# A part of the query weights loaded ahead of two ring blocks, and a gate block multiplied one key block sooner, in a hybrid attention and retrieval layer

## The chip, the cores and the metric

The kernel runs on all 8 cores of one Trainium2 chip. Cores 0 to 3 are one die, cores 4 to 7 the other. Each core runs the same program on its own 32 of the 256 latent tokens and reads all the weights for itself; no core waits for another. The metric is the device time of the slowest core in microseconds (us), so a gain counts only where the core that ends last has it. A profile is one execution, seen on the slowest of its cores; the trace holds all eight.

## The reference

One layer over 256 latent tokens and 256 context tokens, width 1024:

```
mod = silu(c) @ w_ada + b_ada            # 6 parts: shift, scale, gate, twice
h   = modulate(rmsnorm(x), sh1, sc1)
q, k, v = split(h @ w_in)                # neighbourhood heads and differential heads
y   = concat(neighbourhood_attention, differential_attention) @ w_out
x1  = x + gt1 * rmsnorm(y)
h2  = modulate(rmsnorm(x1), sh2, sc2)
s   = (h2 @ peer_wq) . peer_keys         # product keys, top 16 of 16 x 16 per head
out = x1 + gt2 * rmsnorm(sum of 16 x 8 gated experts, rows of peer_u and peer_v)
```

`w_ada` is 24 MB, `peer_wq` 8 MB, and each core gathers the expert rows that its tokens choose. All is float32.

## The kernel before

The program is written out by hand for each engine, with semaphores between them. What orders the work around the change:

**The SyncE queue** (SP) issues nearly all loads. Its instructions run in order, and a wait on a semaphore holds back all loads written behind it. The transfers it issues queue up in turn: each is spread over the core's 16 DMA engines.

**The ring for `w_ada`.** The 24 pieces of `w_ada` (1 MB each, two to a block, twelve blocks) go through `ada`, a ring of four pieces. `load_ada(first, last)` issues pieces in order; piece n waits until the multiplication has used up piece n - 4, which it reads from `ada_used`. Blocks 0 to 3 are scale and shift for the first norm, `GT1` = 4 and 5 the first gate, `SC2` = 6 and 7 and `SH2` = 8 and 9 the second scale and shift, `GT2` = 10 and 11 the last gate. `ada_block(b, bank)` on TensorE multiplies pieces 2b and 2b + 1.

**Places in SBUF used twice.** `place2` first holds `wqa`, the weights of the queries; later its first half holds the query, score and probability tiles, and the whole of it the first half of `peer_wq` (`wq[0]`). `load_wq(1)` fills the second half of `place2` (2 MB). It needs only that the multiplication with `wqa` is over (`q_done`). `load_wq(0)` needs the first half and waits for `ph_done`. `place13` holds key weights, then `wo` and `wv`, later the keys and `xq` (this core's own rows of x).

**TensorE in order** (`Lnnn` are lines of the kernel): the keys in `keys_unit` (L959 to L961), the queries (L1031, `q_done`), `keys_block(4)`, `ada_block(4)`, `keys_block(5)`, the scores 0 and 1 (L1021), `late_columns(4)` (L933), `keys_block(6)`, `ada_block(5)`, `keys_block(7)`, `late_columns(5)`, the other scores, the transposes, `ada_block(6)`, the probabilities times h (L1089, `ph_done`), times `wv` (L1100, `att_done`), `ada_block(7)`, times `wo` (L1115), then the normalisation of y (L1121), which waits for ScalarE. ScalarE, in its own order, first copies `xq` (L501) and then half of y (L504). Then blocks 8 and 9, `h2`, `peer_wq` (L1138), the top 16 on VectorE, and 32 rounds of gathers by GpSimd (L386) with a dot product (L868) and a product (L1164) each.

Of the kernel before, what the change touches and what calls it, by code (L numbers as in the profile page):

```python
# [12 lines left out]
P = 128  # L13
# [21 lines left out]
NQ = T // NCORES  # L35
# [15 lines left out]
UNITS = 2 * NC  # L51
KRING = 4
GT1, SC2, SH2, GT2 = 4, 6, 8, 10
# [32 lines left out]
def program(nc, x_d, xq_d, c_d, cst_d, rotq_d, tab_d, mask_d, gain_d, b_d, bias_d, ada_d, wk_d, wqa_d, wv_d, wo_d, wq_d, keys_d,  # L86
# [7 lines left out]
    with whole:  # L94
        def on(name, shape, dt=f32, stack=whole):
            return stack.enter_context(nc.sbuf_tensor(name, shape, dt))

        def sem(name):
            return whole.enter_context(nc.semaphore(name))
# [12 lines left out]
        wo = place13[:, 0:NC * D].rearrange("p (c n) -> p c n", c=NC)  # L112
        wv = place13[:, NC * D:].rearrange("p (c n) -> p c n", c=NC)
# [27 lines left out]
        with ExitStack() as early:  # L141
            wk_hi = on("wk_hi", [P, KRING, 4, P], f32r, early)
        g2m = on("g2m", [P, D])
# [57 lines left out]
        wo_loaded = [sem(f"wo_loaded{k}") for k in range(2)]  # L201
# [8 lines left out]
        zeroed, gg1_zeroed, g2m_zeroed, pad_zeroed, silu_done, brow_ready = map(  # L210
            sem, ["zeroed", "gg1_zeroed", "g2m_zeroed", "pad_zeroed", "silu_done", "brow_ready"])
# [6 lines left out]
        k_units, kctx_copied, kmul_done, k_roped, kn_copied = map(  # L218
            sem, ["k_units", "kctx_copied", "kmul_done", "k_roped", "kn_copied"])
# [39 lines left out]
        def units_of(b):  # L259

            return 5 + b if b < 4 else 2 * b + 2

        def late_bank(b):

            return (3, 2) if b <= SC2 else (2, 3) if b == SH2 + 1 else (6, 7)
# [7 lines left out]
        @block.sync  # L273
        def _(sp):
            def load_ada(first, last):
                for n in range(first, last):
                    if n >= RING:

                        sp.wait_ge(ada_used, n - RING + 1)
                    sp.dma_start(ada[:, n % RING, :, :], ada_d[n]).then_inc(ada_loaded[n % RING], 16)  # L280

            for t in range(TILES):
                sp.dma_start(xN[:, t, :], x_d[:, t, :]).then_inc(x_loaded[t], 16)
            def load_wk(k):
                sp.dma_start(wk[:, 2 * k:2 * k + 2, :, :].rearrange("p u c n -> p (u c n)"),
                             wk_d[k]).then_inc(wk_loaded[k], 16)

            load_ada(0, 4)
            load_wk(0)
            load_ada(4, 6)  # L290
            load_wk(1)
            load_ada(6, 2 * GT1)
            load_wk(2)
            load_wk(3)
            sp.dma_start(tab[0:HD // 2, 0:R_MASK], tab_d).then_inc(tab_loaded, 16)
            sp.dma_start(tab[:, R_MASK:R_END], mask_d).then_inc(mask_loaded, 16)
            for k in range(2):
                sp.dma_start(wqa[:, 4 * k:4 * k + 4, :], wqa_d[:, 4 * k:4 * k + 4, :]).then_inc(wqa_loaded[k], 16)
            for k in range(4, UNITS // 2):
                load_wk(k)  # L300
            load_ada(2 * GT1, 2 * SC2)
            sp.dma_start(bias[:, :, 0:NWIN], bias_d).then_inc(bias_loaded, 16)

            sp.wait_ge(k_units, units_of(3))
            sp.dma_start(wo[:, 0:4, :], wo_d[:, 0:4, :]).then_inc(wo_loaded[0], 16)
            load_ada(2 * SC2, 2 * SH2)
            sp.wait_ge(k_units, UNITS)
            sp.wait_ge(g2m_zeroed, 1)
            sp.dma_start(g2m[0:P:NQ, :], gain_d[1]).then_inc(g2_loaded, 16)
            sp.dma_start(wv, wv_d).then_inc(wv_loaded, 16)  # L310
            sp.dma_start(wo[:, 4:8, :], wo_d[:, 4:8, :]).then_inc(wo_loaded[1], 16)
            load_ada(2 * SH2, 2 * SH2 + 2)


            def load_wq(k):
                sp.dma_start(wq[k // 2][:, 2 * (k % 2):2 * (k % 2) + 2, :],
                             wq_d[k // 2, :, 2 * (k % 2):2 * (k % 2) + 2, :]).then_inc(wq_loaded[k], 16)

            sp.wait_ge(q_done, 1)
            load_wq(1)  # L320
            sp.wait_ge(ph_done, NC)
            load_wq(0)

            sp.wait_ge(att_done, 1)
            sp.dma_start(xq[0:NQ, :], xq_d).then_inc(xq_loaded, 16)
            load_ada(2 * SH2 + 2, 2 * GT2)
            load_wq(2)
            load_wq(3)
            sp.dma_start(keys, keys_d).then_inc(keys_loaded, 16)

            sp.wait_ge(h2_ready, 2)
            sp.dma_start(g2m[0:P:NQ, :], gain_d[2]).then_inc(g3_loaded, 16)
            load_ada(2 * GT2, 2 * ADA_BLOCKS)
            sp.wait_ge(out_ready, 1)
            sp.dma_start(out_d, fo[:, :]).then_inc(out_stored, 16)
            sp.wait_ge(out_stored, 16)
# [554 lines left out]
        def _(pe):  # L891
# [4 lines left out]
            def ada_block(b, bank):  # L896

                for half in range(2):
                    n = 2 * b + half
                    pe.wait_ge(ada_loaded[n % RING], 16 * (n // RING + 1))  # L900
                    for g in range(4):
                        c = 4 * half + g
                        last = mm(PB[bank][groups[g], :], cS[:, c, :], ada[:, n % RING, g, :],  # L903
                                  start=(half == 0), stop=(half == 1))
                    last.then_inc(ada_used, 1)
                    if half == 0 and b >= GT1:

                        k = b - GT1
                        for g in range(REP):
                            part = slice(P * g, P * (g + 1))  # L910
                            mm(PB[bank][groups[g], part], ident[0:8, k:k + 1].to_broadcast([8, NQ]),
                               brow[:, part], start=False, stop=False)
# [10 lines left out]
            def late_columns(b):  # L923

                if SH2 <= b < GT2:
                    pe.wait_ge(sh2_rows_ready, b - SH2 + 1)
                else:
                    pe.wait_ge(rows_ready, b + 1 if b < SH2 else b - 1)
                if GT1 < b <= SH2:
                    pe.wait_ge(late_ready, b - GT1)  # L930
                elif b > GT2:
                    pe.wait_ge(late_ready, b - GT1 - 2)
                mm(PB[late_bank(b)[1]][:, :], lat, rows[:, b % 2, :], start=True, stop=True).then_inc(bc_done, 1)  # L933
# [5 lines left out]
            def keys_unit(u):  # L939


                b, half = (u % 4, u // 4) if u < 8 else (u // 2, u % 2)
                bank = b if b < 4 else b % 2
                if u == 0:
                    pe.wait_ge(xT_copied, NC)
                elif b >= 4 and half == 0:
                    if b < 6:
                        pe.wait_ge(kmul_done, 1)
                    else:
                        pe.wait_ge(kn_copied, b - 5)  # L950
                n = LC if b < 4 else NKEYS
                pe.wait_ge(wk_hi_ready, u + 1)
                pe.wait_ge(wk_lo_ready, u + 1)
                for e in range(4):
                    c = 4 * half + e
                    if b == 0:
                        pe.wait_ge(h_hi_ready, c + 1)
                        pe.wait_ge(h_lo_ready, c + 1)
                    mm(PB[bank][:, 0:n], wk_hi[:, u % KRING, e, :], h_hi[:, c, 0:n], start=(c == 0), stop=False)  # L959
                    mm(PB[bank][:, 0:n], wk_hi[:, u % KRING, e, :], h_lo[:, c, 0:n], start=False, stop=False)  # L960
                    last = mm(PB[bank][:, 0:n], wk_lo[:, u, e, :], h_hi[:, c, 0:n], start=False,  # L961
                              stop=(c == NC - 1))
                last.then_inc(k_units, 1)

            def keys_block(b):
                keys_unit(2 * b)
                keys_unit(2 * b + 1)
# [79 lines left out]
            scores(0)  # L1047
            scores(1)
            late_columns(GT1)
            keys_block(6)  # L1050
            ada_block(GT1 + 1, late_bank(GT1)[0])
            keys_block(7)
            late_columns(GT1 + 1)

# [244 lines left out]
```

## Time and profile before

| | |
|---|---|
| device time, three runs | 282.34, 282.4, 283.24 us; median 282.4 us |
| span of the profiled execution, slowest core (core 6) | 282.3 us |
| spans of the eight cores | 278.7 to 282.3 us |
| DMA: bytes of core 6, mean rate over the span | 87.94 MB, 312 GB/s |
| busy share of the span | TensorE 63%, VectorE 44%, ScalarE 22%, GpSimd 19% |

The span reaches from the first to the last instruction on a core. The profiled execution's own time is not listed apart from its span: the span is 0.1 us under the median of the runs. Times within the trace are us from the span's start. The share of DMA is that of the 16 engines that were moving packets; in a short stretch it can stand above 1, since a packet is counted whole. A landing time is from issue to the semaphore that says all of it has arrived.

### The profile page before, as it was taken

How to read it: one execution, taken by the hardware profiler on the slowest of the kernel's cores; microseconds unless marked ns; L12 is line 12 of the kernel's file. 1: busy time of each engine (PE TensorE's matmuls, PEld its weight loads, DVE VectorE, ACT ScalarE, POOL GpSimd, SP SyncE). 2: the span in 40 equal slices, each digit the busy share in tenths (PEclk: the TensorE clock that was granted, in tenths of full speed). 3: DMA queues.
4: the chain of work that ended last, by engine and by line, in shares of the span. 5: the costliest groups of instructions: out<-in, count | busy, mean ns of one | idle time of the engine just before them, and what ended most of it. 6: DMA issues, size and time to landing. Idle time of an engine off the chain costs nothing.

```text
span 282.3 us, 3445 instructions; the slowest of 8 cores (278.7 to 282.3 us)
## 1 busy us (share of the span) xinstructions
PE 177.0 (63%) x1318; PEld 89.4 (32%) x1318; DVE 123.8 (44%) x311; ACT 60.7 (22%) x142; POOL 54.6 (19%) x60
## 2 busy tenths in 40 slices
PE   0049699899999989999178930018847434333333
PEld 0005466686767856672022210001111000000011
DVE  0041641747352332103116059981399454454452
ACT  2523711553240340100245030020011000000000
POOL 2010400505000100000001007751067652000000
PEclk9999989999999999999959985555775555555555
DMA  6999999999996999999999998999999999999960
GB/s 137 270 351 333 334 325 347 327 335 327 320 317 240 341 297 337 305 354 316 313 362 327 345 317 299 297 309 347 334 330 353 337 331 345 346 341 339 322 233 19
DMA packets 12423, 87.94 MB, mean 312 GB/s; under 512 B 1924, under 2 KB 2212, under 8 KB 4088
## 3 DMA queue, kind: packets, MB, share of 16 engines
q1 hardware_dynamic: 7296, 53.99, 58.2%
q0 software_dynamic: 4752, 33.56, 35.1%
q10 hardware_dynamic: 360, 0.19, 0.3%
q8 instruction: 10, 0.16, 0.2%
q14 instruction: 5, 0.04, 0.0%
HBM read 87.59 MB, written 0.13 MB: 311 GB/s over the span
## 4 chain that ended last, share of the span: by engine, by line
PE 38%; DMA 23%; issue 22%; DVE 9%; ACT 3%; POOL 2%; SPq 1%; POOLq 0%; DVEq 0%; ACTq 0%
DMA ada<-in_ada 10%; DMA place<-in_uv,expert 9%; PE PB L1089 6%; PE PB L903 6%; PE PB L959 4%; DMA place<-in_xq 4%; PE PB L960 4%; PE PB L961 4%; PE PB L1138 3%; PE PB L1021 2%; PE PB L1121 1%; PE PB L1100 1%; PE PB L933 1%; PE PB L1031 1%; POOL place L353 1%
## 5 line engine op out<-in xcount | busy, mean ns | idle before, releaser
L1164 PE MATMUL PB<-place,bias 128*32 128x256 f32 x256 | 33.0, 608 | 65.6 <-DVE bias L859 64.6
L868 DVE CUSTOM_DVE_ANT_0 place<-place,kT 128x1024 f32<-128x1024 f32 x32 | 39.2, 1226 | 29.6 <-DMA place<-in_uv,expert 29.4
L903 PE MATMUL PB<-ada,cS 128*32 128x512 f32 x192 | 31.4, 740 | 21.2 <-DMA ada<-in_ada 21.2
L386 POOL DMA_INDIRECT place<-in_uv,expert x31 | 34.8, 1122 | 44.4 <-issue 19.5
L1164 PEld LDWEIGHTS PB<-place,bias 128*32 128x32 f32 x256 | 7.4, 138 | 90.5 <-issue 90.5
L959 PE MATMUL PB<-h_hi,wk_hi 128*128 128x512 f32 (+1 forms) x64 | 24.3, 380 | 1.0 <-DVE h_lo L589 1.0
L550 ACT ACTIVATE gelu<-dots 128x1 f32<-128x1 f32 x32 | 6.5, 203 | 82.6 <-DVE dots L868 81.4
L960 PE MATMUL PB<-h_lo,wk_hi 128*128 128x512 f32 (+1 forms) x64 | 23.1, 361 | 0.0
L961 PE MATMUL PB<-h_hi,wk_lo 128*128 128x512 f32 (+1 forms) x64 | 23.0, 359 | 0.0
L344 POOL TENSOR_TENSOR arms<-stat,mhalf 128x1 f32<-128x1 f32 x4 | 2.2, 556 | 98.4 <-DVE stat L561 98.4
L1089 PE MATMUL PB<-place 128*128 128x384 f32 (+1 forms) x64 | 17.7, 435 | 0.0
L903 PEld LDWEIGHTS PB<-ada,cS 128*32 128x32 f32 x192 | 4.7, 120 | 32.6 <-issue 24.5
L959 PEld LDWEIGHTS PB<-h_hi,wk_hi 128*128 128x128 f32 x64 | 12.2, 190 | 6.6 <-issue 3.5
L353 POOL TENSOR_SCALAR place<-place,g1c,modc 128x256 f32<-128x256 f32 x8 | 7.1, 894 | 31.2 <-DVE g1c L615 31.2
L1089 PEld LDWEIGHTS PB<-place 128*128 128x128 f32 x64 | 10.8, 190 | 7.1 <-issue 1.3
L960 PEld LDWEIGHTS PB<-h_lo,wk_hi 128*128 128x128 f32 x64 | 12.2, 190 | 1.3 <-issue 0.2
L961 PEld LDWEIGHTS PB<-h_hi,wk_lo 128*128 128x128 f32 x64 | 12.1, 190 | 1.4
L595 DVE TENSOR_TENSOR wk_lo<-place,wk_hi 128x512 fp32r<-128x512 f32 x16 | 11.4, 752 | 1.6 <-ACT wk_hi L432 1.6
L432 ACT CAST wk_hi<-place 128x512 fp32r<-128x512 f32 x16 | 9.3, 620 | 10.6 <-DMA place<-in_wk 10.6
L933 PE MATMUL PB<-rows,rep 128*128 128x512 f32 x16 | 9.4, 680 | 1.6 <-DVE rows L582 1.6
L859 DVE TENSOR_SCALAR bias<-rep,gelu,gate 128x32 f32<-128x32 f32 x32 | 9.5, 298 | 0.4 <-ACT gelu L550 0.3
L584 DVE COPY rows<-PB 128x512 f32<-128x512 f32 x4 | 2.8, 692 | 15.0 <-PE PB L903 15.0
(175 smaller groups left out, 215.5 us busy)
## 6 DMA issues: line engine op xcount, KB each, us to landing
ada<-in_ada SPq DMA_DIRECT2D x24, 1024.0 KB, 14.9
place<-in_wq SPq DMA_DIRECT2D x4, 2048.0 KB, 23.7
place<-in_wk SPq DMA_DIRECT2D x8, 512.0 KB, 25.4
place<-in_wqa SPq DMA_DIRECT2D x2, 2048.0 KB, 24.6
place<-in_wo SPq DMA_DIRECT2D x2, 2048.0 KB, 21.8
place<-in_wv SPq DMA_DIRECT2D x1, 4096.0 KB, 16.4
place<-in_x SPq DMA_DIRECT2D x4, 512.0 KB, 9.4
place<-in_keys SPq DMA_DIRECT2D x1, 1024.0 KB, 28.1
```

The lines of the kernel that those rows point to most:

```text
L353: nc.gpsimd.tensor_scalar(hT[:, c, 0:CTX], hT[:, c, 0:CTX], g1c[:, c, 1:2], shift(c, 1), ALU.mult, ALU.add).then_inc(hc_ready, 1)
L386: nc.gpsimd.indirect_dma_start(out=gather_buffer(s % GBUF), out_offset=None, in_=uv_d[:, :], in_offset=bass.IndirectOffsetOnAxis(ap=expert ...
L595: v.tensor_tensor(wk_lo[:, u, :, :], wk[:, u, :, :], wk_hi[:, u % KRING, :, :].bitcast(f32), ALU.subtract).then_inc(wk_lo_ready, 1)
L859: v.tensor_scalar(wS[:, s % 4, :], rep[:, 0:NQ], gelu[:, s:s + 1], gates[:, s:s + 1], ALU.mult, ALU.mult).then_inc(w_ready, 1)
L868: v.tensor_tensor_reduce(products, gather_buffer(s % GBUF)[:, 0:D], h2, 1.0, 0.0, ALU.mult, ALU.add, accum_out=dots[:, s:s + 1]).then_inc( ...
L903: last = mm(PB[bank][groups[g], :], cS[:, c, :], ada[:, n % RING, g, :], start=(half == 0), stop=(half == 1))
L933: mm(PB[late_bank(b)[1]][:, :], lat, rows[:, b % 2, :], start=True, stop=True).then_inc(bc_done, 1)
L959: mm(PB[bank][:, 0:n], wk_hi[:, u % KRING, e, :], h_hi[:, c, 0:n], start=(c == 0), stop=False)
L960: mm(PB[bank][:, 0:n], wk_hi[:, u % KRING, e, :], h_lo[:, c, 0:n], start=False, stop=False)
L961: last = mm(PB[bank][:, 0:n], wk_lo[:, u, e, :], h_hi[:, c, 0:n], start=False, stop=(c == NC - 1))
L1089: last = mm(out[:, 0:n], hN[:, t, c * P:(c + 1) * P], PT[:, t, 0:n], start=(t == 0), stop=(t == 2))
L1164: last = mm(PB[4][groups[g], 0:T], wS[:, s % 4, :], gather_buffer(s % GBUF)[:, D + T * g:D + T * (g + 1)], start=(s == 0), stop=(s == SLOT ...
```

## The change

Two edits. On SyncE, the four pieces of `load_ada(2 * SC2, 2 * SH2)` (12 to 15) are cut in two and two: between them stands now the wait for `q_done` and `load_wq(1)`, which stood behind pieces 16 and 17 before. On TensorE, `ada_block(GT1 + 1)` changes places with `keys_block(6)`. No other instruction is added, removed or changed.

```diff
             sp.dma_start(wo[:, 0:4, :], wo_d[:, 0:4, :]).then_inc(wo_loaded[0], 16)
-            load_ada(2 * SC2, 2 * SH2)
+            load_ada(2 * SC2, 2 * SC2 + 2)
+            def load_wq(k):
+                sp.dma_start(wq[k // 2][:, 2 * (k % 2):2 * (k % 2) + 2, :],
+                             wq_d[k // 2, :, 2 * (k % 2):2 * (k % 2) + 2, :]).then_inc(wq_loaded[k], 16)
+            sp.wait_ge(q_done, 1)
+            load_wq(1)
+            load_ada(2 * SC2 + 2, 2 * SH2)
             sp.wait_ge(k_units, UNITS)
             sp.wait_ge(g2m_zeroed, 1)
             sp.dma_start(g2m[0:P:NQ, :], gain_d[1]).then_inc(g2_loaded, 16)
             sp.dma_start(wv, wv_d).then_inc(wv_loaded, 16)
             sp.dma_start(wo[:, 4:8, :], wo_d[:, 4:8, :]).then_inc(wo_loaded[1], 16)
             load_ada(2 * SH2, 2 * SH2 + 2)
-            def load_wq(k):
-                sp.dma_start(wq[k // 2][:, 2 * (k % 2):2 * (k % 2) + 2, :],
-                             wq_d[k // 2, :, 2 * (k % 2):2 * (k % 2) + 2, :]).then_inc(wq_loaded[k], 16)
-            sp.wait_ge(q_done, 1)
-            load_wq(1)
             sp.wait_ge(ph_done, NC)
             load_wq(0)
...
             scores(1)
             late_columns(GT1)
+            ada_block(GT1 + 1, late_bank(GT1)[0])
             keys_block(6)
-            ada_block(GT1 + 1, late_bank(GT1)[0])
             keys_block(7)
```

## Rows read from the trace of the kernel before

**Rows 1.** Spans and granted TensorE clock of the cores.

```profile
core 0: 279.0 us, clock 0.794
...
core 3: 281.9 us, clock 0.792
core 4: 281.7 us, clock 0.798
...
core 6: 282.3 us, clock 0.791
```

**Rows 2.** The page of core 6: DMA busy in 40 slices, in tenths.

```profile
DMA  6999999999996999999999998999999999999960
```

**Rows 3.** Core 6, chain that ended last, in time: start, us, what.

```profile
82.65 0.86 PE PB L933 x2
...
87.35 0.99 PE PB L903 x8
...
109.91 0.86 PE PB L933 x2
...
123.72 3.71 PE PB L1100 x192
127.45 11.70 DMA place<-in_xq
```

**Rows 4.** Core 6, SyncE's issues in time: start, length, line, transfer, count.

```profile
40.51 9.11 SPq L280 DMA_DIRECT2D ada<-in_ada  x4
...
65.05 0.33 SPq L305 DMA_DIRECT2D place<-in_wo  x1
73.71 16.37 SPq L280 DMA_DIRECT2D ada<-in_ada  x4
...
95.51 0.39 SPq L310 DMA_DIRECT2D place<-in_wv  x1
...
105.83 18.25 SPq L316 DMA_DIRECT2D place<-in_wq  x2
```

**Rows 5.** Core 6, us to landing: wo's first half; pieces 11, 12, 15; wv; wo's second.

```profile
place<-in_wo SPq DMA_DIRECT2D x1, 2048.0 KB, 20.6
...
ada<-in_ada SPq DMA_DIRECT2D x1, 1024.0 KB, 32.3
...
ada<-in_ada SPq DMA_DIRECT2D x1, 1024.0 KB, 14.7
...
ada<-in_ada SPq DMA_DIRECT2D x1, 1024.0 KB, 8.3
...
place<-in_wv SPq DMA_DIRECT2D x1, 4096.0 KB, 16.4
...
place<-in_wo SPq DMA_DIRECT2D x1, 2048.0 KB, 23.1
```

**Rows 6.** Core 6, stretches: engines' busy us, then PEclk, DMA share, GB/s.

```profile
82.00:98.00 16.00, 16.00 (x102) 12.07 (x101) 5.64 (x13) 3.73 (x9) 0.95 (x1) 1.00 0.90 310
98.00:112.00 14.00, 13.10 (x80) 8.03 (x79) 4.28 (x8) 4.00 (x10) 0.00 (x0) 1.00 0.92 301
112.00:136.00 24.00, 22.66 (x295) 12.44 (x293) 5.28 (x13) 1.90 (x5) 0.55 (x1) 1.00 1.00 324
```

**Rows 7.** Core 4, the same view.

```profile
60.00:82.00 22.00, 21.93 (x165) 14.85 (x164) 13.60 (x28) 8.25 (x17) 5.18 (x6) 1.00 1.01 334
82.00:98.00 16.00, 16.00 (x108) 12.52 (x107) 5.48 (x12) 3.40 (x8) 0.95 (x1) 1.00 0.99 311
112.00:136.00 24.00, 21.28 (x291) 11.68 (x289) 4.89 (x13) 1.89 (x5) 0.55 (x1) 1.00 0.98 321
```

**Rows 8.** Core 5, the same view.

```profile
82.00:98.00 16.00, 16.00 (x107) 12.53 (x106) 5.47 (x12) 3.40 (x8) 0.95 (x1) 1.00 0.93 295
```

**Rows 9.** Core 3, the same view.

```profile
82.00:98.00 16.00, 16.00 (x102) 12.14 (x101) 5.91 (x12) 3.90 (x10) 0.95 (x1) 1.00 0.82 285
```

**Rows 10.** Core 0, chain that ended last: the wait for xq.

```profile
125.93 10.48 DMA place<-in_xq
```

## The prediction

> **What bounds the kernel now.** I read the page's slices first. The DMA engines are 90% busy or more in 35 of the 40 slices of 7.06 us; the first and the last two apart, the low one is slice 12 (counted from 0), from 84.7 to 91.8 us, with 6 tenths; slice 24 has 8 [rows 2]. So the kernel is a queue of transfers, and idle time of that queue is what there is to win.
>
> Next, the chain that ended last. Around the change it runs over TensorE up to the product with `wv` (from 123.72, 3.71 us). Then, for 11.70 us from 127.45, it waits for `xq`, a load of 128 KB, and goes on through ScalarE's copies to the normalisation of y [rows 3]. A transfer that small does not take 11.70 us; it stands behind what SyncE issued before it. At that place the end is set by when the queue has worked off its bytes, not by TensorE, and a TensorE that arrives a little sooner or later at 127.45 changes nothing.
>
> Third, SyncE's issues. Pieces 12 to 15 go out in one row of 16.37 us from 73.71 [rows 4]: 12 and 13 wait for the two halves of block 4, but 14 and 15 for those of block 5, whose first half is multiplied at 87.35 [rows 3]. Nothing else may be issued meanwhile. The last of the four goes out at about 89.8 (73.71 + 16.37, less the 0.33 us that an issue takes). Piece 12 landed 14.7 us after its issue, at 88.4, piece 13 shortly behind it: the queue ran dry. Piece 15 landed 8.3 us after its issue, at 98.1: it had little ahead of it [rows 4, 5].
>
> Last, the stretches by core. From 82 to 98 us core 6 kept its DMA engines 0.90 busy, core 3 0.82, but core 4, which ends 0.6 us before core 6, 0.99 [rows 1, 6, 7, 9]. The hole is not the same everywhere, and the slowest core counts.
>
> **The change part by part.** *Moving `load_wq(1)`.* It removes 2 MiB from behind pieces 16 and 17 (issued at 105.83 [rows 4]) and puts it behind piece 13, at about 75.4 (73.71, half a block of 0.99, two issues of 0.33 [rows 3, 4]). Its wait, on the end of the queries, is for something past by then: these stood ahead of block 4 on TensorE, and piece 12 was already waiting for block 4. What is queued behind that wait on SyncE is pieces 14 and 15, which wait longer anyway. Cost of the wait: 0; of the issue 0.33 us, hidden behind those waits. No byte is added.
>
> *Moving block 5 before `keys_block(6)`.* TensorE does the same work in another order; block 5 starts where the broadcast before it ends, at 83.51 (82.65 + 0.86) instead of 87.35 [rows 3], so pieces 14 and 15 are issued 3.8 us sooner. The cover: `keys_block(6)` ends where block 5 ended, `keys_block(7)` starts where it did. It costs something only if block 5's own weights are late. Piece 11 was issued at 49.3 (40.51 + 9.11 less 0.33) and landed 32.3 us later, at 81.6 [rows 4, 5]; its new use comes no sooner than 84.5 (83.51 and a half block of 0.99), 2.9 us later. Without that cover TensorE would reach 127.45 later by what is lacking, still behind the 11.70 us for `xq`.
>
> *What the hole is worth on core 6.* From the landing of `wo`'s first half, at 85.65 (65.05 + 20.6), to that of `xq`, at 139.15 (127.45 + 11.70), the queue moved pieces 12 to 15, `wv`, the rest of `wo`, pieces 16 and 17, `load_wq(1)` and `load_wq(0)` and `xq`: 4 + 4 + 2 + 2 + 2 + 2 + 0.13 MiB, 16.9 MB [rows 3 to 5]. It took 53.5 us. At the 324 GB/s of the unbroken stretch from 112 to 136 [rows 6] it would take 52.2 us. The hole is worth 1.3 us. Bounds: below, the bytes that 82 to 98 lacks against that rate, (324 - 310) x 16 / 324 = 0.7 us; above, all of the engines' idle time, 0.10 x 16 + 0.08 x 14 = 2.7 us [rows 6]. I take 1.3, which counts exactly the bytes ahead of `xq`.
>
> *What is late next.* All that was behind piece 13 now has 2 MiB more ahead of it, 6.5 us at 324 GB/s, less the 1.3 us won: 5.2 us. `wv` lands at 117.1 instead of 111.9 (95.51 + 16.4); it is wanted at 123.72. `wo`'s second half lands at 124.2 instead of 119.0; its product comes after 127.4. Piece 15 lands at 103.3; block 7 comes after 127.4. The gain row for `g2m`, issued just ahead of `wv`, lands at about 103.3; it is wanted for the broadcast at 109.91, one step of VectorE before it, so 6 us less that step are left [rows 3 to 5]. No wait takes the place of the one removed. Behind `xq` nothing changes but the clock on the wall: the loads of the rest of `peer_wq`, the keys and the last pieces are issued by events of the same chain, and the DMA engines stay busy to the end [rows 2]. That a sooner `xq` is a sooner end is seen on core 0: `xq` landed there at 136.4, 2.7 us before core 6, and it ended 3.3 us before core 6 [rows 1, 3, 10].
>
> *The other cores.* Core 3: 0.18 x 16 = 2.9 us of idle at most, so about 279.0 to 281.0. Core 4: idle 0.01 x 16 = 0.2 us, but by bytes (321 - 311) x 16 / 321 = 0.5 us; above, if its partner's 0.07 x 16 = 1.1 us came to it too, 1.3 us [rows 7 to 9]. I take 0.6, near the bytes: 281.1. Core 6: 282.3 - 1.3 = 281.0. So core 4 and core 6 end together, at 281.1, and with the 0.1 us between span and median the device time is **281.2 us**.
>
> **A rule against it.** Row first: while its neighbours' queues stood still, core 4's did not, and it ran at 311 GB/s from 82 to 98, below its 334 from 60 to 82 [rows 7]. It took no profit from the others' hole. The Trainium skill, "HBM Reference", section "Specifications (TRN2)", says that the two cores of a pair share one memory domain's bandwidth, and that a core streaming alone goes well above its share. By that rule a hole of one core would be given to its partner, to fill it would take that back, and the sum would be no gain, 282.4 us; by the row it stays 281.2. Core 4's row speaks against it, but core 4 and its partner (core 5, 0.93 busy) had a small hole only. It is the first rival.
>
> **The rivals.** *The hole is no loss, or the last core has none* (within 0.3%). Core 4 gains only its 0.2 us of idle time and ends at 281.5, or what its neighbours now draw in the hole is taken from it and it stays at 281.7 or above; device time 281.6 to 282.8. For it: 0.99 busy [rows 7]. Against it: its rate did not rise when theirs fell.
>
> *All idle time comes back* (faster). If the low rates from 98 to 112 (0.92 busy on core 6) are the hole's after-effect, core 6 gains 2.7 us and core 3 up to 2.9; with core 4 gaining its 1.3, the device time is 279.7 to 280.5. Against it: nothing waits to be issued there but `wv` and `wo`, already queued.
>
> *The rate falls when nobody pauses* (slower). Place: the DMA queue from 82 to 139. Core 4, the one without a hole, ran at 311 GB/s. If core 6 ran so over its 16.9 MB, it would need 54.4 us instead of 53.5 and end 0.9 us later, 283.3 us. It decides from 316 GB/s (16.9 MB in 53.5 us) downwards. Against it: 112 to 136 had no pause either on any of the cores shown, at 321 to 324 GB/s [rows 6, 7].
>
> **How the numbers follow.** What can be told from no change here is about 0.3%, 0.85 us. The forecast (280.5 to 281.5) has a chance of 0.45, all idle time back 0.18: faster 0.63. No loss or core 4 without gain: 0.27, same. The falling rate, and whatever else goes wrong with it: 0.10, slower. The range of 8 in 10 leaves out the far end of "all idle time" and the slower case with the last of "same": 279.8 to 282.6 us.
>
> **What would show it.** Right: slice 12 of DMA no longer low; `load_wq(1)` issued near 75.4 and pieces 14 and 15 near 84 to 86; piece 15, `wv` and the second half of `wo` landing some 5 us later, with no wait of TensorE for them; `xq` landing at about 137.8 on core 6, 10.4 us from its issue instead of 11.7, and the normalisation of y as much sooner. Wrong: TensorE waits for `ada` in block 5 or for `wv` at L1100; or the hole is filled and `xq` lands no sooner, with the rate from 98 to 136 lower than before; or `xq` lands sooner and the gathers start no sooner, since something behind it was the limit.

## The result, and the profile after

The change made the kernel faster, by more than the range allowed: 279.26 us (median of 4 runs, 278.29 to 280.59) against 282.69 us for the kernel before (4 runs), a ratio of 0.9886 with a 95% interval of 0.9856 to 0.9915. Forecast were 281.2 us and 279.8 to 282.6. Two repetitions gave 0.9896 [0.9864, 0.9928] and 0.9868 [0.9839, 0.9897]. In the kernel after, all lines behind SyncE's program stand one further down (its L904 is L903 of before).

The page's slices of DMA, on core 2, the slowest of this execution:

```profile
DMA  6999999999999999999999996999999999999970
```

The low slice 12 of [rows 2] is gone. A low one stands at slice 24, where the gathers start (at 166.2 us on this core; as the mean of the cores at 163.2 to 164.5 in three traces of the changed kernel, 166.9 and 168.6 in two of the kernel before).

Core 6, SyncE's issues (start, length, line, transfer, count), against [rows 4]:

```profile
39.09 10.29 SPq L280 DMA_DIRECT2D ada<-in_ada  x4
...
63.86 0.33 SPq L305 DMA_DIRECT2D place<-in_wo  x1
72.52 1.68 SPq L280 DMA_DIRECT2D ada<-in_ada  x2
74.24 0.74 SPq L310 DMA_DIRECT2D place<-in_wq  x1
83.38 1.67 SPq L280 DMA_DIRECT2D ada<-in_ada  x2
...
94.33 0.39 SPq L319 DMA_DIRECT2D place<-in_wv  x1
```

Where one row of 16.37 us stood, the load of the query weights now goes out at 74.24 and pieces 14 and 15 from 83.38 on. This core runs 1.2 to 1.4 us ahead of the other trace from the first of these issues on, so landings are compared by their length.

Core 6, from issue to landing, against [rows 5]: the first half of `wo`, piece 15, `wv`, the second half of `wo`.

```profile
place<-in_wo SPq DMA_DIRECT2D x1, 2048.0 KB, 20.4
...
ada<-in_ada SPq DMA_DIRECT2D x1, 1024.0 KB, 17.4
...
place<-in_wv SPq DMA_DIRECT2D x1, 4096.0 KB, 20.2
...
place<-in_wo SPq DMA_DIRECT2D x1, 2048.0 KB, 26.0
```

`wv` took 20.2 us instead of 16.4, `wo` 26.0 instead of 23.1: less than the 5.2 us that I had added to each. Nothing on TensorE waits for them.

Core 6, the chain that ended last (start, us, what), against [rows 3]:

```profile
122.54 3.71 PE PB L1101 x192
126.27 8.45 DMA place<-in_xq
```

`xq` now lands 8.45 us after its issue instead of 11.70. Forecast were 10.4.

Cores 6 and 4 by stretch (engines' busy us, PEclk, DMA share, GB/s), against [rows 6, 7]. Core 6:

```profile
82.00:98.00 16.00, 16.00 (x106) 12.49 (x106) 5.39 (x13) 3.40 (x8) 0.95 (x1) 1.00 1.00 349
98.00:112.00 14.00, 13.11 (x78) 7.83 (x77) 4.00 (x8) 3.53 (x8) 0.00 (x0) 1.00 1.02 349
112.00:136.00 24.00, 21.48 (x292) 11.79 (x290) 5.08 (x13) 3.14 (x7) 0.55 (x1) 1.00 0.95 320
```

Core 4:

```profile
82.00:98.00 16.00, 16.00 (x105) 12.35 (x104) 5.50 (x12) 3.40 (x8) 0.95 (x1) 1.00 0.99 343
```

Here is what I had mis-sized. From 82 to 112 the queue, when it does not run dry, moves 349 GB/s, not 324; the 324 that I took as its pace came from 112 to 136, and that stretch runs at 320 after the change too. And core 4, the one "without a hole", rose from 311 to 343 GB/s at the same share of 0.99.

**Measures for all the runs.** The *leg* is the time from the landing of `wo`'s first half to that of `xq`. *Idle* is 30 us x (1 - DMA share from 82 to 112). The last two columns are the *span* and the idle time in the whole of it: the span less the time of all packets, shared out over the 16 engines. All but the ratio are means of the eight cores, and come from one profiled execution for each trace.

| kernel | idle, us | leg, us | ratio of device time, 95% interval | span, us | idle in it, us |
|---|---|---|---|---|---|
| before, two traces | 2.6, 2.4 | 53.7, 53.4 | 1 | 280.5, 276.7 | 15.6, 16.4 |
| changed, three traces | 0 | 50.2, 50.2, 50.3 | 0.9886, 0.9896, 0.9868 | 275.4, 273.9, 273.9 | 13.8, 13.1, 13.7 |
| SyncE edit alone | 0 | 50.0 | 0.9888 [0.9857, 0.9919] | 273.2 | 12.9 |
| TensorE edit alone | 2.7 | 53.0 | 0.9994 [0.9970, 1.0017] | 276.7 | 16.3 |
| pause made longer | 6.1 | 57.6 | 1.0171 [1.0137, 1.0205] | 281.7 | 20.9 |
| load behind piece 15, both edits | 0 | 50.0 | 0.9902 [0.9880, 0.9924] | 274.1 | 13.7 |
| load behind piece 15, alone | 1.1 | 51.7 | 0.9978 [0.9955, 1.0001] | 275.4 | 14.8 |
| load left out | 2.1 | 49.0 | 0.9849 [0.9814, 0.9884] | 272.4 | 17.1 |
| `xq` ahead of `load_wq(0)` | 0 | (45.1) | 0.9955 [0.9935, 0.9975] | 275.8 | 15.0 |
| `xq` between two halves of it | 0 | (47.0) | 0.9819 [0.9782, 0.9855] | 272.8 | 12.6 |

In the last two the leg has other bytes ahead of `xq`. Span less idle time, the time for which the engines are busy, is 260.2 to 260.8 us in the second trace of before and in every kernel of an experiment that loads the same bytes; only the first trace of before (264.8) and that of the changed kernel (261.6) lie above. So these spans differ by the idle time of the queue, wherever in the span it lies, one us for one; the leg tells only where it lay.

### The profile page after: what moved, and what is told of

Its sections match the earlier page's. It is cut to its first block, busy times and chain, and to the rows that moved or that the text cites. A ratio compares the mean times of both kernels' runs of the same rounds, so it can differ in the third digit from the quotient of the medians.

```text
span 277.9 us, 3445 instructions; the slowest of 8 cores (271.5 to 277.9 us)
## 1 busy us (share of the span) xinstructions
PE 173.7 (63%) x1318; PEld 89.1 (32%) x1318; DVE 124.1 (45%) x311; ACT 60.6 (22%) x142; POOL 54.7 (20%) x60
## 4 chain that ended last, share of the span: by engine, by line
PE 41%; DMA 27%; issue 21%; DVE 4%; ACT 3%; POOL 2%; SPq 1%; POOLq 0%; DVEq 0%; ACTq 0%
DMA place<-in_uv,expert 13%; DMA ada<-in_ada 10%; PE PB L904 7%; PE PB L1090 6%; PE PB L960 4%; PE PB L962 4%; PE PB L961 4%; DMA place<-in_xq 4%; PE PB L1139 3%; PE PB L934 2%; PE PB L1022 2%; PE PB L1122 1%; PE PB L1101 1%; PE PB L1032 1%; POOL place L354 1%
## 5 line engine op out<-in xcount | busy, mean ns | idle before, releaser
L1165 PE MATMUL PB<-place,bias 128*32 128x256 f32 x256 | 33.6, 618 | 67.5 <-DVE bias L860 43.3
L387 POOL DMA_INDIRECT place<-in_uv,expert x31 | 34.0, 1098 | 45.7 <-issue 18.3
L904 PE MATMUL PB<-ada,cS 128*32 128x512 f32 x192 | 28.6, 682 | 19.6 <-DMA ada<-in_ada 19.6
L960 PE MATMUL PB<-h_hi,wk_hi 128*128 128x512 f32 (+1 forms) x64 | 23.6, 369 | 0.9 <-DVE h_lo L590 0.9
L904 PEld LDWEIGHTS PB<-ada,cS 128*32 128x32 f32 x192 | 4.6, 116 | 30.7 <-issue 24.9
L934 PE MATMUL PB<-rows,rep 128*128 128x512 f32 x16 | 8.4, 618 | 1.6 <-DVE rows L583 1.6
L562 DVE TENSOR_SCALAR stat<-stat 128x1 f32<-128x1 f32 (+1 forms) x4 | 0.6, 158 | 19.0 <-ACT place L412 13.2
```

What stands on the lines that cost most here:

```text
L387: nc.gpsimd.indirect_dma_start(out=gather_buffer(s % GBUF), out_offset=None, in_=uv_d[:, :], in_offset=bass.IndirectOffsetOnAxis(ap=expert ...
L1165: last = mm(PB[4][groups[g], 0:T], wS[:, s % 4, :], gather_buffer(s % GBUF)[:, D + T * g:D + T * (g + 1)], start=(s == 0), stop=(s == SLOT ...
```

## The experiments

**Both edits again** (twice).

> The changed kernel once more, as the measure for the others. Two theories. Idle: the time won is the idle time of the DMA engines from 82 to 112 us, all of it (mean of the cores about 2.8 us), and nothing else. Rate: the idle time is only a part; after a pause the queue is shallow and moves its bytes slower for some 30 us, although its engines count as busy. Both expect of this run: ratio about 0.988, and the leg of the queue from the landing of the first half of wo to that of xq (mean of eight cores; 53.7 us before) about 50.2 us.

> The changed kernel on the same chip, as the measure for the run beside it: ratio 0.987 to 0.991, the leg from the landing of the first half of wo to that of xq 50 to 50.5 us.

Measured: 278.98 against 282.09 us, and 278.78 against 282.22; leg 50.2 and 50.3. The effect stands on other executions: the mean of all cores' spans fell from 277.1 to 274.4 and from 277.2 to 274.1 us, the slowest from 280.1 to 277.0 and from 280.4 to 276.8.

**Each edit alone.** First SyncE's, with TensorE's order as before:

```diff
             late_columns(GT1)
-            ada_block(GT1 + 1, late_bank(GT1)[0])
             keys_block(6)
+            ada_block(GT1 + 1, late_bank(GT1)[0])
             keys_block(7)
```

> Only the SyncE edit: load_wq(1) ahead of pieces 14 and 15; block 5 stays behind keys_block(6). Pieces 14 and 15 go out near 88.5 and 89.8 as before, but the 2 MiB cover the time up to about 97. Both theories: no pause from 82 to 98, the leg within 0.5 us of that of both edits (50.2), ratio 0.987 to 0.990. If the moved block has a worth of its own, the leg stays above 51.

Measured: 0.9888, leg 50.0. It is the whole gain. Then TensorE's edit alone, on the SyncE order of before:

> Only the TensorE edit: block 5 ahead of keys_block(6); load_wq(1) stays behind piece 17. Pieces 14 and 15 go out near 84.5 and 86 and follow piece 13 without a pause, to about 96 or 97; wv goes out at 95.5. Idle theory: next to no idle time is left, leg 50.3 to 51, ratio 0.988 to 0.991. Rate theory: the queue never holds more than 2 MiB from 88 to 95, leg 52 to 53, ratio 0.994 to 0.998.

Measured: 0.9994, leg 53.0. The leg is what the rate theory had expected (the ratio lies outside what either had), but the idle theory had been given a wrong number: the pause had not closed, it had moved. Core 6 of this run, by stretch:

```profile
84.00:88.00 4.00, 4.00 (x27) 3.16 (x24) 1.79 (x3) 0.00 (x0) 0.00 (x0) 1.00 1.01 363
88.00:92.00 4.00, 4.00 (x27) 4.00 (x26) 0.00 (x0) 0.45 (x1) 0.00 (x0) 1.00 0.99 356
92.00:96.00 4.00, 4.00 (x24) 3.05 (x23) 1.40 (x3) 1.04 (x2) 0.95 (x1) 1.00 0.25 104
```

and SyncE's issues on it:

```profile
72.80 12.53 SPq L280 DMA_DIRECT2D ada<-in_ada  x4
93.94 0.62 SPq L309 DMA_DIRECT2D g2m<-in_gn  x1
94.61 0.39 SPq L310 DMA_DIRECT2D place<-in_wv  x1
```

With pieces 14 and 15 out 4 us sooner, the queue is full until 92 and then dry until `wv` goes out at 94.61: SyncE issues nothing from 85.3 to 93.9. The idle time is 2.7 us as in the kernel before (2.6). The rate while busy is no lower than elsewhere (363 and 356 GB/s at a share near 1). So in these stretches the rate theory has nothing left to explain, and the same bytes with the same idle time gave the same time.

**The pause made longer.**

```diff
-            load_ada(2 * SC2, 2 * SH2)
+            load_ada(2 * SC2, 2 * SC2 + 2)
             sp.wait_ge(k_units, UNITS)
+            load_ada(2 * SC2 + 2, 2 * SH2)
```

> The kernel before, with pieces 14 and 15 issued behind the wait for the last keys, at about 95 instead of 88.5 and 89.8: the pause is made longer by the issue order alone, no byte is added. Idle theory: the leg grows by the idle time added, some 4 us, to 57 to 58, and the device time by as much, ratio 1.013 to 1.016. Rate theory: it grows by more than 1.3 times the added idle time. If xq is not what the end hangs on, the device time grows by less than half of the leg.

Measured: 1.0171; the leg 57.6. Core 6, by stretch:

```profile
88.00:92.00 4.00, 4.00 (x24) 3.47 (x23) 0.00 (x0) 0.45 (x1) 0.80 (x1) 1.00 0.03 12
92.00:96.00 4.00, 4.00 (x26) 3.26 (x25) 2.60 (x4) 1.72 (x4) 0.15 (x1) 1.00 0.63 197
```

The queue all but stands still for four microseconds. Idle time rose by 3.5 us against the first trace of before (6.1 - 2.6), the leg by 3.9, the device time by 4.6 us (286.66 - 282.09): the idle theory's line, a little steeper.

**The load behind pieces 14 and 15**, with both edits and without TensorE's:

```diff
-            sp.wait_ge(q_done, 1)
-            load_wq(1)
             load_ada(2 * SC2 + 2, 2 * SH2)
+            sp.wait_ge(q_done, 1)
+            load_wq(1)
```

> Both edits, but load_wq(1) stands behind pieces 14 and 15, still ahead of the wait for the last keys. Two theories, of what the place of the load has to do with it. Dry queue: only that the queue does not run dry counts. Pieces 14 and 15 go out near 84 and 85, the load at 86, and it covers the time until wv goes out at 95: the leg from the landing of the first half of wo to that of xq is 50 to 50.5 us, ratio 0.988 to 0.991. Place: the load must stand ahead of the pieces that wait; leg above 51.5, ratio 0.993 or more.

> Only load_wq(1) is moved, and to behind pieces 14 and 15, with block 5 left behind keys_block(6). Dry queue: the pieces go out at 88.5 and 89.8 as before, so the pause from 85 to 91 stays; the load comes behind it at 90 and covers nothing but the shallow stretch from 95 on. Leg 52.8 to 53.7, ratio 0.996 to 1.0. Place theory: the same, since the load is not ahead of them. If the load earns its gain merely by going out sooner than wv, the leg is 50 to 51.

Measured: 0.9902 and leg 50.0 with the block moved; 0.9978 and 51.7 without. So the load's place ahead of the waiting pieces is not what counts. With the block moved, pieces 14 and 15 keep the queue fed until the load takes over, and there is no idle time. With the block unmoved the pause from 85 to 91 comes first and cannot be filled afterwards; only the later shallow part is (1.1 us idle of 2.6). Its leg came out a microsecond better than I had expected, 1.7 to 2.0 us shorter than before. The device time fell by less, 0.6 us by the ratio: the profiled execution (280.42 us) was one of the fastest of its kernel (median 281.07).

**The load left out.** The loads of the second quarter of `peer_wq` and the wait for it are gone, so the product at L1138 reads what stands in that place.

```diff
             load_ada(2 * SH2, 2 * SH2 + 2)
...
-            sp.wait_ge(q_done, 1)
-            load_wq(1)
...
             for c in range(NC):
-                pe.wait_ge(wq_loaded[c // 2], 16)
+                if c // 2 != 1:
+                    pe.wait_ge(wq_loaded[c // 2], 16)
```

> The kernel before without load_wq(1) at all: a quarter of the weights of the product at L1138 is not loaded and the product reads what stands in that place. 2 MiB less in the leg, the pause as before. If the leg is the queue's, it falls by the price of 2 MiB, 6.2 us at 337 GB/s, to 47.5; the change took 3.5 of these 6.2 us. If TensorE's path to xq is what counts, it falls by less than 3. The device time falls by about as much as the leg, ratio 0.978 to 0.982, unless the wait for the rest of the loads takes it back.

Measured: 277.7 us, ratio 0.9849, a smaller gain than expected; the leg 49.0, 4.7 us less than before instead of 6.2. With 2 MiB less behind it the queue ran dry again ahead of `ph_done` (mean share 0.63 from 118 to 124). Not to load these 2 MiB at all is worth 4.3 us of device time; to load them in the pause is worth 3.1 to 3.4. Without them the engines are busy for 5.1 us less over the span (255.2 against 260.3), but idle for 0.7 us more; so the 4.3 us are less than what the transfer costs, and the pause takes up about three of its 5.1 us.

**`xq` ahead of `load_wq(0)`**, on the changed kernel. If the end hung on `xq` alone, this would be the better order.

```diff
-            sp.wait_ge(ph_done, NC)
-            load_wq(0)
             sp.wait_ge(att_done, 1)
             sp.dma_start(xq[0:NQ, :], xq_d).then_inc(xq_loaded, 16)
+            sp.wait_ge(ph_done, NC)
+            load_wq(0)
```

> Both edits, and xq issued ahead of load_wq(0) (which then goes out at att_done, 4 us later than now). xq lands near 128.5 to 129.5 instead of 133 to 134. If the end hangs on xq alone, it comes 4 to 5 us sooner than with both edits: ratio about 0.973. If the bytes of the queue are the end's limit behind it, as I expect, the product at L1138 waits for the rest of peer_wq, which lands no sooner: 1 to 2 us sooner, ratio 0.982 to 0.986. If the queue runs dry before xq goes out, nothing is won: 0.989 or above.

Measured: 0.9955, worse than the changed kernel and than I had expected, though `xq` landed at 128.1 instead of 133.2 (means of the cores). The slices of DMA, and TensorE on the slowest core (start, us, line, what, idle before and who ended it):

```profile
DMA  7999999999999999973999999999999999999970
```

```profile
141.51 1.06 PE L903 MATMUL PB<-ada,cS 128*32 128x512 f32 x8 [2.92 <-DMA ada<-in_ada]
...
144.74 1.93 PE L903 MATMUL PB<-ada,cS 128*32 128x512 f32 x8 [1.81 <-DMA ada<-in_ada]
```

The queue ran dry at slices 17 and 18 (118 to 132 us), since what fed it there had been `load_wq(0)`, and everything behind, pieces 18 and 19 first, came later. The gathers start at 163.3 (mean of the cores), no sooner than in the changed kernel, and the idle time of the span is 15.0 us instead of 13.1 to 13.7. It is the same loss at another place.

**`xq` between two halves of `load_wq(0)`**: sooner, with the queue kept fed.

```diff
             sp.wait_ge(ph_done, NC)
-            load_wq(0)
+            sp.dma_start(wq[0][:, 0:1, :], wq_d[0, :, 0:1, :]).then_inc(wq_loaded[0], 16)
             sp.wait_ge(att_done, 1)
             sp.dma_start(xq[0:NQ, :], xq_d).then_inc(xq_loaded, 16)
+            sp.dma_start(wq[0][:, 1:2, :], wq_d[0, :, 1:2, :]).then_inc(wq_loaded[0], 16)
...
-                pe.wait_ge(wq_loaded[c // 2], 16)
+                pe.wait_ge(wq_loaded[c // 2], 32 if c < 2 else 16)
```

> Both edits, load_wq(0) cut in two halves of 1 MiB, and xq issued between them: the first half keeps the queue fed from 122 to 126, the second goes out behind xq. xq lands near 131 instead of 133.5. Dry queue: no idle time is added from 112 to 136 (about 0.975 busy, as with both edits), and the end comes sooner by what the chain gains and the loads behind it allow, 1 to 2.5 us against both edits: ratio 0.981 to 0.986. If the bytes alone set the end, xq is worth nothing: ratio as with both edits, 0.988 to 0.990.

Measured: 276.96 us, ratio 0.9819 [0.9782, 0.9855], beside 0.9868 for the changed kernel on the same chip: the fastest version of this study, though the two intervals overlap a little. `xq` landed at 129.7 (mean) instead of 133.0. The queue was 0.956 busy from 112 to 136 (changed kernel 0.973), and 0.99 instead of 0.86 from 164 to 172, ahead of the gathers: they start sooner (at 160.2 instead of 163.2), into a pause that was still there.

**The kernel before, a second trace.**

> The kernel before once more, for a second trace: in the runs beside the experiments its mean of the eight spans is 277.1 us and the slowest span 280.1, in the trace read ahead of the prediction 280.5 and 282.3. If that trace was of a long execution, the leg from the landing of the first half of wo to that of xq is some 53 us here instead of 53.7, with 2.5 us of idle time from 82 to 112 as there. If the pause is as long but the leg is 52 or less, the 3.5 us that the changed kernel's leg lacks are partly that execution's.

Measured: leg 53.4, idle 2.4 us, spans 273.0 to 280.7. So the leg is no accident of the first execution. The span is: the engines were busy for 264.8 us there and for 260.3 here, for the same bytes, so the trace that the prediction read was of an execution with a slower pace. Core 4 of this trace:

```profile
82.00:98.00 16.00, 16.00 (x97) 11.52 (x96) 5.97 (x13) 3.05 (x7) 0.95 (x1) 1.00 0.73 252
...
88.00:92.00 4.00, 4.00 (x35) 1.91 (x34) 0.69 (x1) 0.45 (x1) 0.00 (x0) 1.00 0.37 53
```

The core that had no hole in [rows 7] has a large one here, and the longest leg of this trace (56.1 us). Which core has the hole changes from one execution to the next.

## Why the prediction was wrong, by its own steps

**What bounds the kernel: right.** The queue of transfers does, around the change, and the spans of all these kernels differ by its idle time. The added pause cost 4.6 us, the removed one gave 3.1 to 3.4, and all kernels without a pause from 82 to 112 and with the old order behind it lie within 0.9868 to 0.9902.

**Which of the two edits does it: half right.** I gave the moved block no price of its own, and it has none: alone it moves the pause, on core 6 from 86 to 92 (share of DMA 0.84, 0.39 and 0.72 in steps of 2 us) to 92 to 96, where SyncE waits for the last keys; beside the load it adds nothing that the runs can tell. But I had not seen that second place where SyncE issues nothing, and my expectation for that run had the pause closed.

**What the hole is worth on core 6: wrong, the step that failed.** The term was 1.3 us; the two traces give 53.5 - 50.5 = 3.0 us on core 6 (85.65 to 139.15 before; 84.26 to 134.72 after) and 3.2 to 3.5 as the mean of the cores. I had divided the leg's bytes by the rate of the next stretch (324 GB/s), as if that were the pace of an unbroken queue. Its own pace is 16.9 MB / 50.2 us = 337 GB/s, and 82 to 112 alone runs at 349 on core 6. The upper bound, the engines' idle time (2.7 us on core 6), was the better measure and still somewhat low: over the runs, each us of idle time goes with 1.0 to 1.4 us of leg (3.9 / 3.5 for the longer pause; 3.5 / 2.6 and 3.2 / 2.4 for its removal; 2.8 / 2.7 from TensorE's edit alone to both). While busy, 82 to 112 moved 305 / 0.915 = 333 GB/s before and 347 / 1.009 = 344 after (means of the cores). The packets within the leg alone say the same: its idle time fell by 2.1 us (2.7 and 2.6 to 0.6 and 0.5), and the other 1.0 to 1.4 us are pace, 329 and 332 GB/s while busy before, 341 to 342 in the changed kernel. Why the pace rises in the leg is open; over the whole span the busy time is no shorter (260.3 us in the second trace of before, 260.2 to 261.6 changed).

**The other cores: wrong.** I let core 4 set the end, with 0.6 us of gain. Its leg fell from 53.8 to 48.9 us, by 4.9, the most of all. One trace's slowest core is not the kernel's: core 4 has a hole of 0.27 x 16 = 4.3 us in the second trace.

**The span against the device time: wrong by little that mattered.** The device times beside the experiments lie 1.75 to 1.92 us above the slowest core's span of the same execution, not 0.1. So the trace read ahead of the prediction, whose own time is not on record, was of an execution some 1.7 us longer than the median of the runs. The difference was asked for, not the level, so only the sum's last line suffers.

**What is late next: right.** `wv`, `wo` and piece 15 landed later, 3.8, 2.9 and 9.1 us by issue to landing (piece 15 was issued sooner), and no one waited. That the queue then stays fed to the end was a little too rosy: it is 0.93 busy from 118 to 124 (mean of the cores), ahead of `ph_done`; I put that down to the 2 MiB that are missing there. That a sooner `xq` is a sooner end held here, but not in general: with `xq` ahead of `load_wq(0)` it landed 5 us sooner still, and the end came later.

**The rivals.** "All idle time comes back" had 279.7 to 280.5 and a chance of 0.18; the medians of 278.8 to 279.3 lie a little beyond it, so this rival came nearest. The falling rate did not come: 345 to 348 GB/s from 82 to 112 without a pause and 337 over the leg (means of the cores), where that rival needed 316 or less. "The hole is no loss" fell with the longer pause. That rests on the whole chip; what one core's pause gives to its partner alone, the rule that was weighed, no run here separates, and each core's trace counts from its own start, so the traces do not tell whether the pauses of partners coincide. Cores 4 and 5 both moved more after the change (311 to 343, 295 to 347 GB/s from 82 to 98), so no loss of one to the other shows.

## What to carry to other kernels

In a kernel that its load queue bounds, price a pause of the queue by the idle time of its engines over all cores, here one us of the span for each, and take the pace from the same transfers unbroken, not from the next stretch; then look for the next place where the issuing engine stands still, for closing one pause alone may only move it. A small transfer that much waits for is best issued as early as the queue can stand without running dry: the same `xq` was worth a gain between two loads and a loss ahead of both. The slowest core of one trace is not a property of the kernel; take a second trace before one core carries the sum.

## What was not expected of the hardware

The eight cores' legs in one trace differ by 4 us in the second trace of before (52.0 to 56.1) and by 6.6 with TensorE's edit alone (49.8 to 56.4), and which core is long changes between executions. The share of DMA in a stretch can hide a low rate: core 4 stood at 0.99 from 82 to 98 both with 311 and with 343 GB/s. Why it was slow at a full share the first time was not settled.
